# Expert weights loaded in groups of four chunks over six passes, attention bias loaded in two halves

**Profiler page.** The page is one execution under the profiler, slowest core; times in us unless marked ns, Lnnn a source line. Parts: engine busy times, 40 slices in busy tenths (PEclk is TensorE's granted clock), DMA queues, the critical chain, the costliest instruction groups (busy, mean ns, idle before and its releaser), DMA issues.

```text
span 1094.4 us, 19148 instructions
## 1 busy us (share of the span) xinstructions
PE 1025.6 (94%) x8204; PEld 678.2 (62%) x8204; DVE 333.9 (31%) x938; ACT 118.8 (11%) x281; POOL 6.2 (1%) x15
## 2 busy tenths in 40 slices
PE   5999999999999999998989998986999998999997
PEld 3867546666666666665656565644666665666564
DVE  1486834213131323131313131310323131313133
ACT  2113622000100010001000000000000000000002
POOL 0000001000000000000000000000000000000000
PEclk9999999989999999999999999997999999999999
DMA  9999949999999999999999999999999999999995
GB/s 374 400 423 394 390 166 396 417 424 390 431 435 426 432 429 435 430 437 426 437 428 435 429 434 430 433 430 430 428 432 428 436 428 435 429 424 426 427 425 212
DMA packets 29470, 450.59 MB, mean 412 GB/s; under 512 B 4408, under 2 KB 7148, under 8 KB 9196
## 3 DMA queue, kind: packets, MB, share of 16 engines
q1 hardware_dynamic: 28308, 447.56, 96.6%
q10 hardware_dynamic: 1112, 2.31, 0.6%
HBM read 448.39 MB, written 1.47 MB: 411 GB/s over the span
## 4 chain that ended last, share of the span: by engine, by line
PE 58%; DMA 37%; DVE 2%; issue 2%; ACT 0%; DVEq 0%; SPq 0%; ACTq 0%
DMA ring<-w_experts 34%; PE bank L1295 26%; PE bank L1375 13%; PE bank L1257 4%; DMA ring<-w_kv 3%; PE bank L1014 3%; PE bank L1134 2%; PE bank L1248 2%; PE bank L1269 1%; PE bank L1291 1%; PE bank L966 1%; DMA work<-bucket_hot 1%; PE bank L1350 0%; PE bank L1119 0%; PE bank L1088 0%
## 5 line engine op out<-in xcount | busy, mean ns | idle before, releaser
L1295 PE MATMUL bank<-ring,late 128*64 128x256 f32 x4096 | 479.0, 382 | 28.1 <-DMA ring<-w_experts 14.1
L1295 PEld LDWEIGHTS bank<-ring,late 128*64 128x64 f32 x4096 | 286.0, 137 | 176.6 <-issue 29.5
L1375 PE MATMUL bank<-ring,late 128*64 128x256 f32 x2048 | 242.0, 387 | 16.4 <-DMA ring<-w_experts 16.4
L1375 PEld LDWEIGHTS bank<-ring,late 128*64 128x64 f32 x2048 | 143.4, 138 | 102.1 <-issue 27.3
L853 DVE TENSOR_TENSOR late<-bank,gates 64x256 f32<-64x256 f32 x128 | 54.0, 422 | 175.1 <-PE bank L1375 174.2
L873 DVE TENSOR_SCALAR late<-bank 128x256 f32<-128x256 f32 x64 | 27.2, 424 | 227.5 <-PE bank L1295 227.5
L866 DVE TENSOR_SCALAR late<-bank 128x512 f32<-128x512 f32 x32 | 22.1, 692 | 212.5 <-PE bank L1295 212.5
L545 ACT ACTIVATE late<-late 128x512 f32<-128x512 f32 x32 | 20.1, 630 | 501.5 <-DVE late L866 501.4
L1248 PEld LDWEIGHTS bank<-late,x_rows 128*128 128x128 f32 x544 | 62.0, 192 | 7.0 <-issue 6.2
L1248 PE MATMUL bank<-late,x_rows 128*128 128x128 f32 x544 | 65.3, 278 | 0.0
L1257 PE MATMUL bank<-late 128*128 128x256 f32 x256 | 62.3, 398 | 0.0
(11 more groups left out here) (179 smaller groups left out, 429.0 us busy)
## 6 DMA issues: line engine op xcount, KB each, us to landing
ring<-w_experts SPq DMA_DIRECT2D x72, 4096.0 KB, 29.1
ring<-w_experts SPq DMA_DIRECT2D x46, 2048.0 KB, 29.1
ring<-w_head SPq DMA_DIRECT2D x36, 1024.0 KB, 18.4
ring<-w_experts SPq DMA_DIRECT2D x4, 1024.0 KB, 32.1
late<-bias_lines SPq DMA_DIRECT2D x1, 2048.0 KB, 32.6
x_rows<-x SPq DMA_DIRECT2D x2, 512.0 KB, 4.8
gates<-b_ada_row SPq DMA_DIRECT2D x2, 512.0 KB, 18.8
ring<-w_kv SPq DMA_DIRECT2D x2, 512.0 KB, 20.7
```

The lines of the kernel that those rows point to most:

```text
L1295: last = pe.matmul(to[half * SLOTS:(half + 1) * SLOTS, c * QW:(c + 1) * QW], xT_e[:, e // 2 % 2, k, odd * SLOTS:(odd + 1) * SLOTS], ring[: ...
L1375: last = pe.matmul(to[rows * SLOTS:(rows + 1) * SLOTS, :], actT[:, blk * P + part * SLOTS:blk * P + (part + 1) * SLOTS], ring[:, n % RING, ...
```

**Timings so far.**

| | us |
|---|---|
| median of 3 runs | 1094.41 (1093.67 to 1096.53) |
| profiled execution, its own time | 1096.16 |
| its span | 1094.4 |
| PE busy | 1025.6 (94%) |
| PEld busy | 678.2 (62%) |
| DVE busy | 333.9 (31%) |
| ACT busy | 118.8 (11%) |
| moved by the DMA engines | 450.59 MB, mean 412 GB/s |
| chain of waits | PE 58%, DMA 37% (ring<-w_experts 34%) |

**Computes.**

```python
def moe_ffn(h, w_router, b_router, w_gate_up, b_gate_up, w_down, b_down):
    ...
    logits = (t @ w_router + b_router).astype(jnp.float32)
    top_val, top_idx = lax.top_k(logits, TOP_K)
    top_w = jax.nn.softmax(top_val, axis=-1)
    combine = jnp.sum(jax.nn.one_hot(top_idx, N_EXPERTS, dtype=jnp.float32) * top_w[..., None], axis=1)
    out = jnp.zeros((B * S, D), jnp.float32)
    for e in range(N_EXPERTS):
        gu = t @ w_gate_up[e] + b_gate_up[e]
        g = jnp.minimum(gu[:, :D_FF], SWIGLU_LIMIT)
        u = jnp.clip(gu[:, D_FF:], -SWIGLU_LIMIT, SWIGLU_LIMIT)
        y = ((u + 1) * (g * jax.nn.sigmoid(SWIGLU_ALPHA * g))) @ w_down[e] + b_down[e]
        out = out + combine[:, e:e + 1] * y
    return out.astype(h.dtype).reshape(B, S, D)

def reference(x, c, g_attn, w_ada, b_ada, w_in, b_in, w_out, b_out, rel_table, sinks,
              g_ffn, w_router, b_router, w_gate_up, b_gate_up, w_down, b_down, g_final):
        ...
        o = jnp.concatenate([o_m.reshape(B, S, D_MOBA), o_s.reshape(B, S, D_SWA_Q)], axis=-1)
        x = x + gate_a * (o @ w_out[l] + b_out[l])

        h = rmsnorm(x, g_ffn[l]) * (1 + scale_f) + shift_f
        x = x + gate_f * moe_ffn(h, w_router[l], b_router[l], w_gate_up[l], b_gate_up[l],
                                 w_down[l], b_down[l])
    return rmsnorm(x, g_final)
```

**Change tried.** In the six passes between the first and the last, one load brings a group of four chunks (8 MB, 64 KB per partition in one run), into four neighbouring slots of the ring, and SyncE waits for all four to be free. `w_experts` is laid out on the host in groups of four to match. TensorE waits once for each group. The first and the last pass go on loading single chunks; four chunks of the first pass (`HALVED`) are now loaded in halves, each after the half that it overwrites. The attention bias (2 MB) is loaded in two halves, one before and one behind the weights of the last projection, with a semaphore each. In the last pass two of the four additions of `x1` come an expert pair earlier.

```diff
@@ -35,6 +35,8 @@
...
 EPB = 4
+GROUP = 4
+SINGLE_FIRST, SINGLE_LAST = (0, 1, 2, 3), (0, 1, 2, 3)
 CPE = 6
@@ -57,6 +59,7 @@
...
 PRE = len(HEAD_CHUNKS)
+HALVED = range(PRE + RING, PRE + RING + 4)
 
@@ -183,6 +186,7 @@
...
         line_out, bias_in, b_out_in = sem("line_out"), sem("bias_in"), sem("b_out_in")
+        bias_first_in = sem("bias_first_in")
         bdown_ready, first_columns, row_scale = sem("bdown_ready"), sem("first_columns"), sem("row_scale")
@@ -221,12 +225,26 @@
         block = ctx.enter_context(nc.Block())
         G, U, T, Y = bank[4], bank[5], bank[6], bank[7]
 
+        def first_of_group(n):
+            return (n - PRE) % GROUP == 0
+
+        def slot_loads(n, closing):
+
+            past = sum(1 for m in range(n + 1) if m % RING == n % RING and
+                       (m < PRE or closing or (m - PRE) // CPE in SINGLE_FIRST or first_of_group(m)))
+            if not closing:
+                return past
+            first_pass = sum(1 for m in range(PRE, PRE + EPB * CPE) if m % RING == n % RING and
+                             (m - PRE) // CPE in SINGLE_FIRST)
+            here = sum(1 for m in range(PRE, n + 1) if m % RING == n % RING and (m - PRE) // CPE in SINGLE_LAST)
+            return past - sum(1 for m in range(PRE, n + 1) if m % RING == n % RING) + first_pass + here
+
         def wait_weights(eng, n, it, opening, closing):
 
-            if n % 2 == 0 or opening:
+            if first_of_group(n):
                 wait_half(eng, n, 0, it)
-            elif closing:
-                wait_half(eng, n, 0, 1)
+            elif opening and (n - PRE) // CPE in SINGLE_FIRST or closing and (n - PRE) // CPE in SINGLE_LAST:
+                eng.wait_ge(half_in[n % RING][0], 16 * slot_loads(n, closing))
 
         def wait_half(eng, n, hf, it=None):
 
@@ -303,12 +321,17 @@
...
                 sp.dma_start(x_rows[:, t, :], x[t * P:(t + 1) * P, :]).then_inc(x_in, 16)
+
+            def load_bias(h0):
+                sp.dma_start(bias[:, h0:h0 + NHM, :],
+                             bass.AP(toeplitz.tensor, toeplitz.offset + 384 * h0, [[1, P], [384, NHM], [1, S]])
+                             ).then_inc(bias_in if h0 else bias_first_in, 16)
+
             for n, (kind, first) in enumerate(HEAD_CHUNKS):
...
                     sp.wait_ge(line_out, 16)
-                    sp.dma_start(bias[:, :, :], bass.AP(toeplitz.tensor, toeplitz.offset, [[1, P], [384, NH], [1, S]])
-                                 ).then_inc(bias_in, 16)
+                    load_bias(0)
                 for hf in range(2):
@@ -323,6 +346,8 @@
...
                     sp.dma_start(dst, src).then_inc(half_in[n % RING][hf], 16)
+                if (kind, first) == KV_S:
+                    load_bias(NHM)
 
@@ -339,31 +364,33 @@
                                      (wr_sb[:, :, :], w_router.rearrange("(k p) n -> p k n", p=P))):
                         sp.dma_start(dst, src).then_inc(wr_in, 16)
 
-            def load_experts(it, p, closing=False, single=False):
+            def load_experts(it, p, closing=False, opening=False):
                 for e in range(EPB):
+                    single = opening and e in SINGLE_FIRST or closing and e in SINGLE_LAST
                     for j in range(CPE):
                         n = PRE + CPE * e + j
-                        pair = bass.ds((p * EPB + e) * (CPE // 2) + j // 2, 1)
-                        if not (single or closing):
-                            if j % 2 == 0:
-                                sp.wait_ge(half_used, it * (2 * EPB * CPE) + (2 * (n + 1 - RING) + 2))
-                                sp.dma_start(ring[:, n % RING:n % RING + 2].rearrange("p r k n -> p (r k n)"),
-                                             w_experts[pair].rearrange("a p c n -> p (a c n)")
+                        at = (n - PRE) % GROUP
+                        group = bass.ds(p * (EPB * CPE // GROUP) + (n - PRE) // GROUP, 1)
+                        if not single:
+                            if at == 0:
+                                sp.wait_ge(half_used, it * (2 * EPB * CPE) + 2 * (n + GROUP - RING))
+                                sp.dma_start(ring[:, n % RING:n % RING + GROUP].rearrange("p r k n -> p (r k n)"),
+                                             w_experts[group].rearrange("a p c n -> p (a c n)")
                                              ).then_inc(half_in[n % RING][0], 16)
-                            continue
-                        sp.wait_ge(half_used, it * (2 * EPB * CPE) + (2 * (n - RING) + 2))
-                        if closing and e == EPB - 1 and j >= 4:
+                        elif opening and n in HALVED or closing and e == EPB - 1 and j >= 4:
 
                             for hf in range(2):
+                                sp.wait_ge(half_used, it * (2 * EPB * CPE) + 2 * (n - RING) + hf + 1)
                                 sp.dma_start(ring[:, n % RING, hf * HT:(hf + 1) * HT].rearrange("p k n -> p (k n)"),
-                                             w_experts[pair, :, j % 2, hf * HT * CW:(hf + 1) * HT * CW].rearrange("a p n -> p (a n)")
+                                             w_experts[group, :, at, hf * HT * CW:(hf + 1) * HT * CW].rearrange("a p n -> p (a n)")
                                              ).then_inc(half_in[n % RING][hf], 16)
-                            continue
-                        sp.dma_start(ring[:, n % RING].rearrange("p k n -> p (k n)"),
-                                     w_experts[pair, :, j % 2].rearrange("a p n -> p (a n)")
-                                     ).then_inc(half_in[n % RING][0], 16)
-
-            load_experts(0, 0, single=True)
+                        else:
+                            sp.wait_ge(half_used, it * (2 * EPB * CPE) + 2 * (n + 1 - RING))
+                            sp.dma_start(ring[:, n % RING].rearrange("p k n -> p (k n)"),
+                                         w_experts[group, :, at].rearrange("a p n -> p (a n)")
+                                         ).then_inc(half_in[n % RING][0], 16)
+
+            load_experts(0, 0, opening=True)
             all_rounds(sp, load_experts, begin=1)
             for n, (t, c) in enumerate(((0, 0), (0, 1), (1, 1), (1, 0))):
                 sp.wait_ge(*((fin_ready, n + 1) if n < 3 else (fin_act, 1)))
@@ -711,6 +738,8 @@
...
                     v.wait_ge(p_turned, h - PB + 1)
+                if h == NHM:
+                    v.wait_ge(bias_in, 16)
                 hh = head_of(h)
@@ -733,7 +762,7 @@
...
 
-            v.wait_ge(bias_in, 16)
+            v.wait_ge(bias_first_in, 16)
             v.wait_ge(wr_in, 16 * 3)
@@ -1269,6 +1298,10 @@
...
 
+            def wait_second_half(n):
+
+                pe.wait_ge(half_in[n % RING][1], 16 * ((PRE - 1 - n % RING) // RING + 2))
+
             def products(e, it, g, banks, second_half, opening, closing):
@@ -1278,6 +1311,8 @@
...
                             wait_weights(pe, n, it, opening, closing)
+                        if k == HT and opening and n in HALVED:
+                            wait_second_half(n)
                         if c == 0 and k == HT and second_half is not None:
@@ -1334,8 +1369,9 @@
...
                                          ).then_inc(comb_turned if t else scattered, 1)
-                    if closing:
-                        add_x1(*divmod(e, 2))
+                    if closing and e < 2:
+                        for t in range(TT):
+                            add_x1(t, e)
                     if not odd:
@@ -1431,7 +1469,7 @@
...
         "w_router": np.asarray(w_router)[0], "b_router": np.asarray(b_router)[0],
-        "w_experts": w_experts.reshape(NE * CPE // 2, 2, P, KT * CW).transpose(0, 2, 1, 3), "b_gate_up": np.asarray(b_gate_up)[0],
+        "w_experts": w_experts.reshape(NE * CPE // GROUP, GROUP, P, KT * CW).transpose(0, 2, 1, 3), "b_gate_up": np.asarray(b_gate_up)[0],
         "b_down": np.asarray(b_down)[0], "g_final": np.asarray(g_final),
```

**After the run.** The kernel now needs 7.1% more time.

The changed kernel takes 1171.99 us (median of 4 runs, 1166.55 to 1179.0) against 1094.19 us before: 1.0706 times the time before, with a 95% interval of 1.0681 to 1.0731.

A forecast was written before the change was run, and what follows sets the result against it. From about 400 us on, the stream of expert weights was taken to bound the kernel. 1094.4 + 24 (start-ups) + 8 (stop at the change of loops) - 1 (bias) - 4 (longer runs) = 1121 us, range 1100 to 1140 us.

The forecast's parts named there:

- the lockstep: Six passes: with two buffers of four chunks, a group is asked for only when TensorE is done with the group two before.
- The direction and the mechanism: Whole kernel: slower, chance 0.87; requests come only 0.2 us before the group under way has landed, leaving each transfer's start-up bare.
- 2 us for each period of twelve chunks: Stream of expert weights: an estimated 2 us lost a period to bare start-up, 24 us in twelve periods.
- a small store: Basis for the start-up estimate: a small store takes 2.1 us from issue to landing.
- every period of the kernel before was already 58.3 us long: Expert weights in the kernel before: twelve chunks (two experts) take 58.3 us, read from 503.95 to 562.23 us.
- The stop at the change of loops: TensorE's one stop of 12.3 us, absorbed before by the queue ahead, costs some 8 us more with two buffers.
- Longer runs: Loads in the six passes: longer runs carry 0.6% more, saving 4 us over six passes.
- The bias in halves: Bias load: in halves it lets the last projection's weights land earlier, worth about 1 us.

**Why the prediction was wrong: right about the lockstep, with terms too small or left out.**

**The main cause.** The changed kernel is 7.1% slower (1171.99 against 1094.19 us) because the ring's eight slots in groups of four are two buffers, and each group is both asked for as a whole and waited for as a whole. With pairs put back in asking and waiting, and all else of the change kept, the kernel took 1093.15 us, 0.998 times the time before. With the 8 MB sent as two loads of 4 MB, but asked and waited for as one group, it took 1170.78 us: neither the size of the load nor the 64 KB run is what costs. With pairs asked for singly and only the wait for four kept it took 1102.07 us; with only the request by four kept, 1103.37 us. So the loss is the closed loop: request only after the last use of four chunks, first use only after the last landing of four. If either end is opened, 0.6% or 0.8% is left of the 7.1%.

**The direction and the mechanism: right.** The prediction said that the request for a group comes about when the transfer under way ends (0.2 us before it), so that the queue runs empty and a bare start-up shows. The trace has no packet start from 500 to 504 us, with TensorE done with the group at 503.1: there the request came 2 us after the last packet had ended. The packet records (packets of 8 KB and more, after 166 us) show 14 stretches of over 0.3 us in which all 16 DMA engines stood still, 42.4 us in all, where the kernel before has none.

**The step that failed first: 2 us for each period of twelve chunks.** A period is the work on two experts, three groups of four. The prediction took it from 58.3 us to 60.3 by a start-up of 2 us. The periods of the changed kernel, from the start of one scatter to the next, are 60.4 to 65.4 us, 62.8 us in the mean without the one in which TensorE stops at the change of loops: 4.5 us more, 54 us over twelve in place of 24. One part was left out and the other was a little too small.

- *TensorE's clock after a wait.* It was not in the sum at all. Windows of the changed kernel, behind a wait of 4.01 us that ended at 544.46 (the granted clock is the third figure from the right):

```profile
544.00:546.00 2.00, 1.54 (x8) 0.97 (x10) 0.00 (x0) 0.00 (x0) 0.00 (x0) 0.50 0.23 98
546.00:548.00 2.00, 2.00 (x13) 1.00 (x12) 0.00 (x0) 0.00 (x0) 0.00 (x0) 0.50 1.06 459
548.00:550.00 2.00, 2.00 (x14) 1.24 (x12) 0.00 (x0) 0.00 (x0) 0.00 (x0) 0.50 1.21 524
550.00:552.00 2.00, 2.00 (x20) 1.28 (x18) 0.00 (x0) 0.00 (x0) 0.00 (x0) 0.90 1.21 524
```

  0.50 is the lower of the two levels, 1.2 GHz. The first 16 products take 3.68 us and the next 32 take 4.75 in place of 1.95 and 3.62 us: 2.9 us on the chain, since the next request waits for them. With six useless products put ahead of the waits for groups that begin with gate or up chunks, the clock stayed up (0.981 in the mean against 0.953), the kernel took 1156.52 us, 15.5 us less, and its undisturbed periods were 60.6 to 60.9 us. That is 2.4 us over 58.3: with the clock taken care of, the 2 us of the prediction were nearly right. The Trainium skill ("TensorE: Matmul & The Clock Gate", section "HAM oscillation — how this bites in real kernels") tells of this pattern, waits for DMA that lower the clock of the products behind them, again and again. This trace agrees in the main: 3.60 and 3.68 us for 16 products behind waits of 6.84 and 4.01 us, though 1.95 us behind one of 3.37 us.
- *A restart costs more than a small store shows.* A load of 8 MB asked for on an empty queue landed 21.7 to 21.9 us after issue, against 19.4 us of pure transfer in the stream before: 2.4 us. The first packets of 64 KB after the gap at 501 us, one per DMA engine, took 2.4 to 3.4 us, 3.0 at the median, against 2.42 us in the stream. The Trainium skill ("DMA: Bandwidth & Descriptors", section "🔬 Anatomy of one DMA — SWDGE (gpsimd) path") fits a fixed cost of about 2.0 us a DMA, on another issuing path. By that figure an estimate for twelve periods is 24 us; with the 2.4 us of this trace it is 29.

**The second step that failed: that every period of the kernel before was already 58.3 us long.** That was read from one stretch (503.95 to 562.23 us). At the beginning of the six passes the scatters of the kernel before start closer together:

```profile
290.99 3.72 PE L1257 MATMUL bank<-late 128*128 128x256 f32 x16
...
343.81 3.72 PE L1257 MATMUL bank<-late 128*128 128x256 f32 x16
...
396.62 3.72 PE L1257 MATMUL bank<-late 128*128 128x256 f32 x16
```

Its periods are 52.8, 52.8 and 56.3 us there, and 52.8 and 52.8 us behind the stop of 12.3 us: TensorE had loaded chunks ahead of it and ran at its own pace, while the DMA engines never stood still. The twelve periods together take 688.3 us, stop included. The changed kernel can't hold such a lead, and its twelve periods take 766.8 us. Of the difference of 78.5 us, 11.1 us are the lead (12 x 58.28 = 699.4 against 688.3), 53.9 us the longer periods, and 13.5 us the period with the stop (76.3 against 62.8). The two kernels with one end of the loop open bear the lead out: the one with only the wait for four took 702.5 us for these twelve periods and the one with only the request by four 699.4 us. So what either of them still loses in time (7.3 and 8.6 us) is no more than this lead.

**The stop at the change of loops: 8 us said, 13.5 us measured.** The six passes lie in two loops, and between them TensorE stands still once. The mechanism held. TensorE stood for 16.0 us there (12.3 before), and the DMA engines were idle for 6.5 and 5.4 us right behind it. Before, the pairs on their way covered it: the stream moved 430 GB/s from 700 to 800 us, and the two periods of 52.8 us behind the stop made up for most of it. The size varies: with the 8 MB sent as two loads the stop was 10.0 us and its period 71.9 us.

**The way into the six passes** was left out. The first group can be asked for only when TensorE is done with four single chunks, at 267.8 us; the DMA engines stood still for 5.8 and 2.5 us before its packets began, and TensorE then waited 8.3 us, so the passes start 9.0 us later. At the end the last pass, with single chunks again, gave 4.7 us back. 9.0 + 78.5 - 4.7 is the 82.8 us between the two spans (1177.2 and 1094.4 us); the medians lie 77.8 us apart.

**Longer runs: 0.6% said, nothing gained.** In an undisturbed stream the packets bear it out: 2.418 us for 64 KB and 1.216 us for 32 KB at the median, which is 434 against 431 GB/s over 16 engines. But the slow packets behind each gap make the mean 2.474 us, and the six passes' transfers took 712.6 us of each engine against 702.6: 10 us more. With 32 KB runs in the same lockstep they took 713.4 us, so it is the gaps and not the run that cost them.

**The bias in halves: 1 us said.** All the side changes together gave 0.2% (ratio 0.998, interval 0.9963 to 0.9997); which of them it was stays open.

**What stays open.** With seven of the eight products of each scatter left out, 3.3 us of TensorE's work a period, the kernel took 1156.02 us: 16 us for 39 us of work. A request that came 1.2 us before the landing of the transfer ahead of it still cost 1.4 us, and the clock still fell behind the waits (0.948 in the mean), so both took part in what was not gained; in what shares was not separated. The gain of 15.5 us from filled waits is the clock's cost less what the filling itself delayed, so the clock cost at least about that.

**What to carry to other kernels.**

In a ring, what counts is how early a request comes before the transfer under way has landed, not how large a load is. Before enlarging a load, compare one buffer's work with one buffer's transfer. Where the two are equal (here 19.2 against 19.4 us) two buffers are not enough: keep more and smaller requests in the queue (here pairs in the same eight slots, 1093.15 us), or open one end of the loop by asking for, or starting on, parts of the group. A third buffer of the same size was not tried here. Base the sum on all the periods of the stream and not on one, since a fast engine's lead is also spent by the change. Where TensorE's waits grow (here from at most 1.9 us to as much as 8.3), they may cost twice, once as waiting and once in the clock behind them.

**What the runs showed of the hardware.**

- The clock did not fall by the length of the wait alone. Behind a wait of 3.37 us the 16 products took 1.95 us, behind one of 2.57 us they took 3.26 us.
- Useless products in a wait shortened this kernel by 15.5 us, 1.3%.
- A load asked for 1.2 us before the one ahead of it had landed still landed 20.8 us after it, against 19.4 us in an unbroken stream; asked for 3.1 us ahead, 19.3 us.
- Doubling the run from 32 KB to 64 KB per partition is worth 0.6% at the median packet, and less than one restart of the queue in each period takes away.
